# Weights stored in memory block by block, as the buffers hold them, in a two-layer mixer kernel

## The diff under test

The host cuts each weight matrix into blocks of 256 or 512 columns and stores a block as `[128 partitions][8 row groups][columns]`. A transfer reads for each partition one run of 8 KB (16 KB for the blocks of 512 columns, 8 runs of 1 KB for a 256-column half of one) in place of eight rows of 1 or 2 KB. The order of the program, the buffers, the waits and the bytes are as before.

```diff
-    d_wmod = din("w_mod", [2, D, 3 * D])
-    d_evin = din("ev_w_in", [D, 4096])
-    d_evout = din("ev_w_out", [D, D])
-    d_odin = din("od_w_in", [D, 2560])
-    d_odout = din("od_w_out", [D, D])
+    d_wmod = din("w_mod_first", [4, 128, 8, 512])
+    d_wlate = din("w_mod_late", [16, 128, 8, 256])
+    d_evin = din("ev_w_in", [16, 128, 8, 256])
+    d_evout = din("ev_w_out", [2, 128, 8, 512])
+    d_odin = din("od_w_in", [10, 128, 8, 256])
+    d_odout = din("od_w_out", [2, 128, 8, 512])
...
-                def fill(w2d, c0):
+                def fill(blocks, blk):
...
-                    gp.dma_start(out=w_of[W_BUFFER[n]][:], in_=w2d[:, c0:c0 + 256].rearrange("(kk p) c -> p kk c", p=128)
-                                 ).then_inc(*done(f"wb{W_BUFFER[n]}", n, 16))
+                    gp.dma_start(out=w_of[W_BUFFER[n]][:], in_=blocks[blk]).then_inc(*done(f"wb{W_BUFFER[n]}", n, 16))
...
-                    gp.dma_start(out=modw[j % nmw], in_=d_wmod[l][:, b * 256:b * 256 + 256].rearrange(
-                        "(kk p) c -> p kk c", p=128)).then_inc(*done(f"mw{j % nmw}", j, 16))
+                    gp.dma_start(out=modw[j % nmw], in_=d_wlate[j]).then_inc(*done(f"mw{j % nmw}", j, 16))
...
-                    gp.dma_start(out=first_w[f], in_=d_wmod[0][:, f * 512:f * 512 + 512].rearrange(
-                        "(kk p) c -> p kk c", p=128)).then_inc(*done(f"mb{f}", "all", 16))
+                    gp.dma_start(out=first_w[f], in_=d_wmod[f]).then_inc(*done(f"mb{f}", "all", 16))
...
-                    gp.dma_start(out=w, in_=(d_evout if l == 0 else d_odout)[:, c0:c0 + n].rearrange(
-                        "(kk p) c -> p kk c", p=128)).then_inc(*done(f"wo{j}", (g, l), 16))
+                    gp.dma_start(out=w, in_=(d_evout if l == 0 else d_odout)[
+                        c0 // 512][:, :, c0 % 512:c0 % 512 + n]).then_inc(*done(f"wo{j}", (g, l), 16))
...
+    blocks = lambda w, n: np.ascontiguousarray(w.reshape(8, 128, -1, n).transpose(2, 1, 0, 3))
```

More of the change, by code:

```diff
@@ L1330, in mod_fill @@
                         pool.wait_ge("filt_pe" if j == 0 else "filt_dve", ("tap", 1, 0 if j == 0 else 7))
-                    l, b = LATE_MOD[j]
-                    gp.dma_start(out=modw[j % nmw], in_=d_wmod[l][:, b * 256:b * 256 + 256].rearrange(
-                        "(kk p) c -> p kk c", p=128)).then_inc(*done(f"mw{j % nmw}", j, 16))
+                    gp.dma_start(out=modw[j % nmw], in_=d_wlate[j]).then_inc(*done(f"mw{j % nmw}", j, 16))
                 def first_fill(f):
@@ L1391, in gpsimd_program @@
                                     ends(pool, ("P", 0, "att"), ("P", 0, "wout"))
-                                fill(d_evin, blk * 256)
+                                fill(d_evin, blk)
                                 if g == "S" and blk % 2 == 1:
@@ L1404, in gpsimd_program @@
                                     mod_fill(j)
-                        base = 2048 if l == 0 else 0
+                        base = 8 if l == 0 else 0
                         for blk in range(8 if l == 0 else 10):
@@ L1432, in gpsimd_program @@
                                 col = (0, 1, 2, 6, 3, 4, 7, 5)[blk] if l == 0 else blk
-                            fill(d_evin if l == 0 else d_odin, base + col * 256)
+                            fill(d_evin if l == 0 else d_odin, base + col)
                         if g == "S" or l == 0:
@@ L2840, in make_in_maps @@
     consts = _core_consts()
+    blocks = lambda w, n: np.ascontiguousarray(w.reshape(8, 128, -1, n).transpose(2, 1, 0, 3))
     shared = {
-        "w_mod": I["w_mod"], "ev_w_in": I["ev_w_in"][0], "ev_w_out": I["ev_w_out"][0],
-        "od_w_in": I["od_w_in"][0], "od_w_out": I["od_w_out"][0],
+        "w_mod_first": blocks(I["w_mod"][0][:, 0:2048], 512),
+        "w_mod_late": np.concatenate([blocks(I["w_mod"][0][:, 2048:], 256), blocks(I["w_mod"][1], 256)]),
+        "ev_w_in": blocks(I["ev_w_in"][0], 256), "ev_w_out": blocks(I["ev_w_out"][0], 512),
+        "od_w_in": blocks(I["od_w_in"][0], 256), "od_w_out": blocks(I["od_w_out"][0], 512),
         "hy_w1": I["hy_w1"][0], "hy_w2": I["hy_w2"][0], "hy_w3": I["hy_w3"][0],
```

## What the kernel has to compute

```python
for layer in range(2):
    hp, gate_p = adaln_in(xp, norm_g[layer], silu(c_ctx) @ w_mod[layer] + b_mod[layer])  # w_mod: 1024 x 3072 a layer
    hs, gate_s = adaln_in(xs, norm_g[layer], silu(c) @ w_mod[layer] + b_mod[layer])
    # layer 0: h @ ev_w_in (1024 x 4096), convolutions, diff attention, y @ ev_w_out (1024 x 1024)
    # layer 1: h @ od_w_in (1024 x 2560), grouped attention,            y @ od_w_out (1024 x 1024)
    xp, xs = xp + gate_p * out_p, xs + gate_s * out_s
return rms_norm(xp), rms_norm(xs), new_diff_k, new_diff_v, new_gqa_k, new_gqa_v
```

## The kernel as it stood

| what | value |
|---|---|
| profiled execution | 815.19 us, span 813.8 us (core 3, prompts) |
| spans of the cores | prompts 811.8 to 813.8 us, latents 748.9 to 754.4 us |
| TensorE busy | 700.7 us (86%) |
| VectorE, ScalarE, GpSimd busy | 484.0, 440.8, 138.4 us |
| mean granted TensorE clock, core 3 | 0.953 |
| chain that ended last | PE 59%, DVE 15%, ACT 12%, issue 7%, DMA 6% |
| a block of ev_w_in, issue to landing | 9.6 us median (20 transfers into sb_wbuf) |
| a 1024 KB (as bf16) piece of w_mod at the start | 32.4 us median (4 transfers) |
| ev_w_out into sb_hT | 9.3 us |
| issue of a block on GpSimd | 884 ns mean (20 transfers) |
| read from HBM, written | 101.87 MB, 20.97 MB |

### Profiler output for the unedited kernel

The page is one execution under the profiler, slowest core; times in us unless marked ns, Lnnn a source line. Parts: engine busy times, 40 slices in busy tenths (PEclk is TensorE's granted clock), DMA queues, the critical chain, the costliest instruction groups (busy, mean ns, idle before and its releaser), DMA issues.

```text
span 813.8 us, 14617 instructions; the slowest of 8 cores (748.9 to 813.8 us)
## 1 busy us (share of the span) xinstructions
PE 700.7 (86%) x4852; PEld 403.9 (50%) x4852; DVE 484.0 (59%) x926; ACT 440.8 (54%) x932; POOL 138.4 (17%) x108
## 2 busy tenths in 40 slices
PE   2389998988878988999997879889897999998893
PEld 0244443465555654444575656644644654563551
DVE  4834766763359866759853378753642673453585
ACT  2525586522267755554522468469645548944552
POOL 3000100110042411201210134202005421010000
PEclk9999999999978999999998959999999999999997
DMA  8995973779662008846888360049754006477022
GB/s 190 242 149 122 195 100 41 91 96 164 124 130 34 2 1 104 104 52 79 104 130 143 97 99 2 1 56 157 139 95 53 2 1 81 73 140 229 1 105 106
DMA packets 102363, 77.98 MB, mean 96 GB/s; under 512 B 3753, under 2 KB 97611, under 8 KB 102284
## 3 DMA queue, kind: packets, MB, share of 16 engines
q0 software_dynamic: 82240, 45.88, 44.8%
q1 hardware_dynamic: 20044, 31.10, 11.2%
HBM read 101.87 MB, written 20.97 MB: 151 GB/s over the span
## 4 chain that ended last, share of the span: by engine, by line
PE 59%; DVE 15%; ACT 12%; issue 7%; DMA 6%; DVEq 0%; SPq 0%; ACTq 0%; POOLq 0%
PE pball L877 13%; PE pball L1009 12%; PE pball L1230 11%; PE pball L1100 7%; DVE sb_region L2268 4%; PE pball L1186 3%; ACT sb_region L1827 3%; PE pball L709 2%; ACT sb_region L1830 2%; DVE sb_region L2271 2%; PE pball L1132 2%; DMA ndk<-sb_ring 2%; DMA sb_wbuf<-ev_w_in 2%; ACT sb_region L1864 2%; PE pball L1141 1%
## 5 line engine op out<-in xcount | busy, mean ns | idle before, releaser
L1908 ACT ACTIVATE sb_region<-pball 128x1024 bf16<-128x1024 f32 x64 | 63.4, 1017 | 38.7 <-PE pball L1132 38.7
L1009 PE MATMUL pball<-sb_region,sb_wbuf 128*128 128x512 bf16 x320 | 75.3, 385 | 4.6 <-DMA sb_wbuf<-ev_w_in 4.6
L1009 PE MATMUL pball<-sb_hT,sb_wbuf 128*128 128x512 bf16 x320 | 75.0, 384 | 4.2 <-DMA sb_wbuf<-ev_w_in 2.7
L1898 ACT COPY sb_ring<-pball 128x256 f32<-128x256 f32 x80 | 29.7, 373 | 59.2 <-PE pball L1100 20.3
L2181 DVE SCALAR_TENSOR_TENSOR sb_region<-sb_region,sb_vA 128x1024 f32<-128x1024 f32 x24 | 30.8, 1285 | 35.6 <-ACT sb_region L1758 35.6
L1230 PE MATMUL pball<-sb_wide,sb_ybuf 128*128 128x256 bf16 (+1 forms) x256 | 49.6, 340 | 1.2 <-DVE sb_ybuf L2589 0.9
L1009 PEld LDWEIGHTS pball<-sb_region,sb_wbuf 128*128 128x128 bf16 x320 | 30.7, 98 | 39.6 <-issue 6.7
L1009 PEld LDWEIGHTS pball<-sb_hT,sb_wbuf 128*128 128x128 bf16 x320 | 30.7, 99 | 39.5 <-issue 6.7
L1186 PE MATMUL pball<-sb_region 128*128 128x130 bf16 x512 | 39.8, 237 | 10.8 <-DVE sb_ring L2558 10.3
L2268 DVE TENSOR_TENSOR sb_region<-sb_region,sb_spec 128x1024 bf16<-128x1024 bf16 x64 | 40.0, 686 | 13.9 <-ACT sb_region L1807 11.6
L1702 ACT ACTIVATE sb_ring<-sb_x 128x1024 bf16<-128x1024 f32 (+1 forms) x32 | 33.2, 1036 | 23.8 <-DVE sb_x L2628 18.6
(11 more groups left out here) (214 smaller groups left out, 1529.7 us busy)
## 6 DMA issues: line engine op xcount, KB each, us to landing
sb_wbuf<-ev_w_in POOLq DMA_DIRECT2D x20, 512.0 KB, 9.6
sb_x<-xp SPq DMA_DIRECT2D x16, 512.0 KB, 8.5
y_p<-sb_x SPq DMA_DIRECT2D x16, 512.0 KB, 5.1
sb_wbuf<-od_w_in POOLq DMA_DIRECT2D x14, 512.0 KB, 7.8
sb_ring<-ev_w_in POOLq DMA_DIRECT2D x12, 512.0 KB, 8.4
sb_x<-w_mod POOLq DMA_DIRECT2D x4, 1024.0 KB, 32.4
sb_modw<-w_mod POOLq DMA_DIRECT2D x8, 512.0 KB, 6.6
sb_ring<-w_mod POOLq DMA_DIRECT2D x8, 512.0 KB, 6.8
```

The costliest lines, as they stand in the source:

```text
L1009: mm = te.matmul(pb[b], wb[:, kc, c2 * 128:(c2 + 1) * 128], HT(*a.tag)[:, kc, tb * 512:(tb + 1) * 512], start=(kc == 0), stop=(kc == 7))
L1908: ac.activation(E[i % 8], pball[:, b * 512:(b + 2) * 512], AF.Exp, scale=a.scale).then_inc(*done("att_act", (a.tag, "E", i)))
```

## Timing with the edit

Slower: a run takes 1.4% more time than it did.

The changed kernel takes 827.5 us (median of 4 runs) beside 814.3 us before (median of 4 runs now). The ratio is 1.0141, 95% interval [1.0097, 1.0186], slower by 11.5 us (7.9 to 15.1). It compares averages and leaves out runs such as that of 875.46 us among these four, in which the cores of one die had a lower granted clock (0.87 to 0.90 in place of about 0.96). The profiled execution took 827.48 us. The prompt cores still end last: 819.9 to 826.1 us, the latents 750.4 to 754.2 us.

The account below looks back on a forecast made before the run. TensorE, busy 700.7 of 813.8 us on the prompt cores, sets the end, so only its stops for transfers can come back: 7.5 us of idle time, 1.5 at the output weights and 1 at the start make 10 us; 805 us, between 798 and 811.5.

Parts of the forecast that it names:

- The crowded start gives 1 us.: Start of the prompt cores: 1 us gained, as the chain there runs mostly through the filter and not through transfers.
- Long packets hold an engine several times as long, and small transfers wait behind them.: Slower side: small stores of keys wait behind long packets; about 819 us; slower by over 0.5% had chance 0.03.
- The same rival: Slower side, about 819 us: also the granted clock drops where TensorE loses its pauses; slower by over 0.5%, chance 0.03.
- A packet of 8 KB read costs 164 to 330 ns in place of 568.: Weight loads: eight short packets (568 ns) become one of 164 ns by bytes written or 330 ns by bytes read.
- the 2 to 3.2 us forecast: A block of 256 columns falls from 4.5 us to 1.3 to 2.6 us, so lands 2 to 3.2 us earlier.
- Of 10.0 us of idle time 7.5 come back, and 1.5 us at the output weights.: TensorE's idle time behind the store and at two late blocks: about 7.5 us back; first attention's output weights: 1.5 us.
- stores: Stores of keys queued beside the loads, the longer 9.75 us; TensorE idle 2.70 us behind the store.
- first block: First of two late weight blocks on the path, 8.01 us; TensorE idle 2.71 us there.
- second block: Second of two late weight blocks on the path, 7.57 us; TensorE idle 4.63 us there.

## Review

### Why the prediction was wrong

**The main cause.** While both queues are full, the DMA engines serve GpSimd's and SyncE's queues packet for packet (1386 and 1388 packets before, 438 and 440 after). At the start of a prompt core, eight weight transfers stand in one queue, and the tables and rows of x in the other. The change makes a weight packet six times as long there (107 to 639 ns between 10 and 30 us), so SyncE's queue gets 440 turns in 20 us where it had 1388, and moves 0.36 MB where it had moved 3.97 MB. ScalarE begins with the last tile of x at 60.4 us in place of 35.4 us, 25 us later; the first convolution starts 20 us later, at 76.9 us in place of 57.05 (the other 5 us were slack), and the kernel takes 827.5 us in place of 814.3. With only these eight transfers put back to rows the kernel took 0.9922 [0.9892, 0.9952] of the time before; with only these eight in blocks 1.0246 [1.0190, 1.0302], the worst of all. With all weights in blocks but padded, so that the packets are short again, it took 0.9964 [0.9939, 0.9988], and the start was as before: the length of the packet does it, not the place in memory. (Padding also makes GpSimd's eight issues slow again, which is 2.8 us in all and too little for 20.)

**"The crowded start gives 1 us."** This is the step that failed. The prediction counted the start as a gain of 1 us, because the chain before ran there through the filter and not through transfers, and put nothing for what longer weight packets do to the queue beside them. That chain says only that the transfers had slack; the change used up 5 us of it and took 20 us more. The profile before had the warning. Eight weight transfers were issued ahead of the last rows of x, the pieces of w_mod took 32.4 us to land, and the engines had no time to spare up to the first convolution. Window, length, busy times, PEclk, DMA share (1.04) and GB/s, kernel before:

```profile
0.00:57.00 57.00, 23.96 (x220) 13.59 (x220) 32.01 (x77) 20.79 (x46) 7.87 (x13) 1.00 1.04 195
```

On full engines a cheaper transfer in one queue is not a gain for the other.

**"Long packets hold an engine several times as long, and small transfers wait behind them."** The prediction named this as the way to a slower kernel, at 819 us, and gave a slower kernel a chance of 0.03, but placed it at the stores of keys. The mechanism was right and the place wrong: the 20 us were lost at the start. At the stores, TensorE's idle time is 1.8 us in the changed kernel and 2.6 us before (median of the four prompt cores, first attention projection). It grows where the start is not late, to 3.9 us with the first eight transfers put back to rows, but it is already 3.3 us with padded, short runs, so long packets are not shown to be the reason.

The same rival had the granted clock fall. It rose: the mean granted clock of the prompt cores, averaged over the runs that were compared, is 0.956 before, 0.962 with the first eight transfers put back, 0.965 in the changed kernel and 0.958 with padded runs. What raises it is not shown.

**"A packet of 8 KB read costs 164 to 330 ns in place of 568."** The record of one packet came out at the upper end, that of the bytes read: where GpSimd's queue has the engines alone, it takes 320 ns (the kernel in which GpSimd waits for x, 51 to 59 us), and eight of 512 B take 8 x 60 = 480 ns (the kernel before, 54 to 58 us):

```profile
q0 software_dynamic: 411, 1.50, 102.7%
```

```profile
q0 software_dynamic: 1483, 0.75, 139.5%
```

But these times are not what the engines lose, since short records overlap (139.5%). In both windows the queue writes 187 GB/s: 1.50 MB in 8 us and 0.75 MB in 4 us. Alone on full engines, this queue moved weights no faster in long packets than in short ones. A block still lands 2.4 us earlier for ev_w_in (9.6 to 7.2) and 1.3 us for od_w_in (7.8 to 6.5), the first within the 2 to 3.2 us forecast, the second below. Of this 0.34 us is the shorter issue on GpSimd; where the rest comes from is open.

**"Of 10.0 us of idle time 7.5 come back, and 1.5 us at the output weights."** Too high. TensorE's idle time at the places that made up the 10.0 us, median of the four prompt cores (us):

```
                             stores  first block  second block   sum
before                         2.6       3.1          4.6       10.2
the change                     1.8       0.2          2.9        4.9
first eight put back to rows   3.9       0.2          2.9        7.0
padded, short runs             3.3       1.2          4.1        8.6
```

The changed kernel took back 5.3 us of it, and where the start is as before 3.2 us, since TensorE then waits longer behind the stores. The load of the output weights on the chain stayed (9.34 and 10.06 us). With the first eight transfers put back to rows the later ones gained 6.4 us (3.9 to 8.8) in all, in place of 9. It is not settled how much of that is the length of the run: with blocks in memory but short runs the kernel already took some 2.9 us less. At the second block the two can be told apart: of 4.6 us, 0.5 us went with the place in memory and 1.2 us more with the long runs. The higher granted clock has a share too, since TensorE sets the end; no run measured it alone.

**The order can mend it too.** With every transfer in its new form and only GpSimd's later issues held until x had landed, the first convolution starts at 58.7 us and the kernel took 0.9951 [0.9928, 0.9974] of the time before.

### What to carry to other kernels

Before making the packets of one queue longer, look for a stretch where the engines are full and another queue carries something urgent, and count its packets: each of them may wait for one of the longer ones. Many small tables ahead of the urgent load make it worse, since each small packet pays a whole turn. Keep bulk transfers short there, or issue them after what is needed first; elsewhere they may be long, which was worth 6.4 us here together with the new place in memory.

### What the runs showed of the hardware

- Two busy queues got the same number of packets, not the same time or bytes: 438 and 440 between 10 and 30 us with packets of GpSimd's queue at 639 ns, 1386 and 1388 at 107 ns.
- A cast load from float32 to bf16 costs by the bytes read. Alone on full engines it wrote 187 GB/s, so it read 374 GB/s, with runs of 1 KB (kernel before, 54 to 58 us) as with runs of 8 KB (the kernel in which GpSimd waits for x, 51 to 59 us). The rows of x and the last table, loaded without a cast, come at 390 GB/s (kernel after, core 5, 54 to 58 us; packets, MB, share):

```profile
q1 hardware_dynamic: 486, 1.56, 96.0%
```

- One packet points the same way: 320 ns for 8 KB read and 4 KB written, while the output rows at the end, 4 KB packets without a cast, move 102 GB/s at a share of 0.26, about 167 ns each. The tail of the kernel after (window, length, busy times, PEclk, DMA share, GB/s):

```profile
783.00:825.00 42.00, 30.61 (x229) 17.16 (x226) 29.25 (x52) 17.59 (x37) 0.00 (x0) 0.90 0.26 102
```

- Issuing a block on GpSimd fell from 884 to 540 ns with 128 runs in place of 1024, and was 874 ns with padded runs. That the eight weight transfers enter their queue sooner can't explain the late x: eight issues shorter by 0.34 us are 2.8 us, and the last rows of x land 23 us later. No run separated the two by itself, since padded runs restore both the short packets and the slow issue.
- Where the engines were full and the weight packets long, SyncE needed 23.47 us for four issues that had taken 1.96 us.
